# Order of the folded attention weights in a one-core encoder trunk: both key halves first, then all score weights; output-weight steps wait for their own head's values

## The chip, the cores and the metric

One core of one Trainium2 chip runs one launch of the kernel, in float32, with batch 1, 1024 positions and 1024 channels. The metric is the time of one execution on the device in microseconds (us), the median of several runs. PE (TensorE) does the matmuls, ACT (ScalarE), DVE (VectorE) and POOL (GpSimd) the elementwise work; SP (SyncE) only issues DMAs here, and POOL and ACT issue some too.

## The reference, cut to what matters

```python
x = x + rmsnorm(mixer(rmsnorm(x, norm_mix_pre)), norm_mix_post)      # GLA and gated MLP
q = (xn @ w_xq).reshape(B, S, 4, 256)                                # xn = rmsnorm(x, norm_x_pre)
kv = rmsnorm(mem, norm_mem) @ w_xkv                                  # 256 memory tokens
k, v = kv[..., :1024], kv[..., 1024:]                                # 4 heads of 256 each
s = einsum('bshd,bmhd->bhsm', q, k) * 256 ** -0.5
p = softmax(s)
x = x + rmsnorm(einsum('bhsm,bmhd->bshd', p, v) @ w_xo, norm_x_post)
x = x + rmsnorm(swiglu_ffn(rmsnorm(x, norm_ffn_pre)), norm_ffn_post)
```

The kernel folds the attention's projections: since the keys do not depend on the positions, it makes "score weights" `w_xq @ k^T` (1024 x 4*256) and "output weights" `v @ w_xo` (4*256 x 1024) at the start, stores them in DRAM, and later multiplies positions by them. All products are made as three float32r matmuls (high by high, high by low, low by high parts).

## The kernel before

**Chunks, steps, pieces.** The list `CHUNKS` (L77) fixes the order of nineteen blocks of weights. The first eight make the folded weights: `xk` 0 and 1 (keys, two halves of two heads each), `xq` 0 and 1 (score weights of these halves), `xv` 0 and 1 (values), `xo` 0 and 1 (output weights, two halves of the output channels). `STEPS` (L121) is derived from it: a key or value chunk has 4 steps, each making one 128-row tile of all 256 memory tokens with 24 matmuls of 128x256; an `xq` chunk has 8 steps of 12 matmuls of 128x256; an `xo` chunk has 8 steps of 6 matmuls of 128x512. Steps are numbered through: before the change s0 to s3 are `xk` 0, s4 to s11 `xq` 0, s12 to s15 `xk` 1, s16 to s23 `xq` 1, s24 to s31 `xv`, s32 to s47 `xo`, and then the mixer's projections and the rest follow. PE runs the steps in this order, each into one of three PSUM banks in turn (`MM_BANKS`), and `wait_free` makes it wait for the evacuation of the step three back.

**Weights.** Every chunk is loaded in four pieces of 512 KB (p0 to p3 are `xk` 0, and so on) through a ring of three raw buffers. SP issues the load of piece p when piece p-3 has been split. A split is one or two ACT instructions that write the high part (L503 plain, L505 with a gain, used for keys and values) and as many of DVE for the low part (L512, L514). The low part's semaphore `lo_split` is what PE and SP wait for. `SPLIT_AT` (L179 to 190) puts the splits at steps: by default those of a chunk are spread over the chunk before it. The split buffers are two chunks deep, and `slot_free` waits for the chunk two back.

**Evacuation.** A key or value step is copied by ACT (L885, high part) and then by DVE (L1226, low part `kv_lo`), which frees the bank. An `xq` or `xo` step is copied by ACT alone to a staging buffer (L893), and POOL stores it to DRAM (L743).

**The input rows beside it.** The eight 128-row tiles of `x` are normalised and transposed in the same stretch. For a tile: SP loads it (L561), two tiles behind, once tile t-2 is transposed; ACT squares it (L831, two instructions with their accumulator reads, `X_SQUARE`), POOL makes the reciprocal root (L732, L735), DVE scales it (L1151, `X_SCALE`), PE transposes it (L1609, `X_TR`), ACT and DVE write the high and low parts (L871, L1197). These tables go by step *number* (squares at steps 7, 9, 13, 15, 18, 21, 25, 26; scales at 8, 10, 13, 15, 19, 22, 25, 26; transposes before steps 12, 14, 16, 18, 24, 25, 27, 29), and the loads by piece number (`X_BEFORE`: before pieces 4, 5, 15, 16, 18, 19, 23, 24).

**Order inside a step.** Each engine has one in-order queue, written by a loop over the steps. ACT at step n: the transposed tile's high part if there is one (after a key or value step the evacuation of step n-1 comes first), the evacuation of step n-1, the splits of step n, the square. DVE at step n: the low parts of the same, the splits, then the scale of an `x` tile, which waits for POOL. POOL at step n: the root of an `x` tile, then the store of step n.

**PE's own waits.** An `xq` chunk starts only when all four of its pieces are split and the last key step of its half is evacuated:

```python
pe.wait_ge(lo_split, splits(4 * c + 3))
pe.wait_ge(free_dve, free_count(SNO["xk", b, 3], "dve"))
```

`xo` 0 starts (s32) only when the last value step, `("xv", 1, 3)`, is evacuated (L1715, L1716).

Of the kernel before, what the change touches and what calls it, by code (L numbers as in the profile page):

```python
# [45 lines left out]
def build(nc, x, mem, norm_mix_pre, w_in, w_gate_up, b_gate, gla_onorm, sg_ln_g, sg_ln_b,  # L46
          w_spatial, b_spatial, w_out, norm_mix_post, norm_x_pre, norm_mem, w_xq, w_xkv,
          w_xo, norm_x_post, norm_ffn_pre, w_ffn_gu, w_ffn_down, norm_ffn_post, out):
    _, T, D = x.shape
    NM = mem.shape[1]  # L50
    KT, TT, MT = D // P, T // P, NM // P
# [22 lines left out]
    wd_dram = nc.dram_tensor("down_sums", [FP, P, 4, CW], F32, kind="Internal").ap()  # L74


    CHUNKS = [("xk", 0), ("xq", 0), ("xk", 1), ("xq", 1), ("xv", 0), ("xv", 1), ("xo", 0), ("xo", 1),  # L77
              ("qk", 0), ("v", 0), ("g", 0), ("sv", 0), ("u", 0), ("wo", 0), ("wo", 1),
              ("s", 0), ("s", 1), ("o", 0), ("o", 1)]
    CNO = {c: n for n, c in enumerate(CHUNKS)}  # L80
    SRC = {"xk": (w_xkv, 0), "xv": (w_xkv, D), "xo": (w_xo, 0), "qk": (w_in, 0),
           "v": (w_in, OFF_V), "g": (w_in, OFF_G), "sv": (w_in, OFF_SV), "u": (w_in, OFF_U),
           "wo": (w_out, 0), "s": (s_dram, 0), "o": (o_dram, 0)}
    NPIECE = 4 * len(CHUNKS)
    NRAW = 3

    def splits(p):
        return p + 1
# [39 lines left out]
    STEPS = []  # L128
    for name, b in CHUNKS:
        if name in ("xk", "xv"):  # L130
# [10 lines left out]
    SNO = {s: n for n, s in enumerate(STEPS)}  # L141
# [8 lines left out]
    def freed_by(s):  # L150
        return "dve" if s[0] in ("xk", "xv", "q", "a", "wo", "o") else "act"

    def free_count(n, who):
        return sum(freed_by(s) == who for s in STEPS[:n + 1])
# [24 lines left out]
    SPLIT_AT = {n: [] for n in range(len(STEPS))}  # L179
    for c, (name, b) in enumerate(CHUNKS):  # L180
        if c == 0:
            continue
        at = {("xk", 1): [("xq", 0, j) for j in (1, 2, 4, 5)],
              ("xv", 0): [("xq", 1, j) for j in (1, 2, 4, 5)]}.get((name, b))
        if (name, b) == ("o", 1):
            at = [("o", 0, j) for j in range(4)]
        if at is None:
            f, n = FIRST[c - 1], LAST[c - 1] - FIRST[c - 1] + 1
            at = [STEPS[f + (j * n) // 4] for j in range(4)]
        for j, s in enumerate(at):  # L190
            SPLIT_AT[SNO[s]].append(4 * c + j)
# [27 lines left out]
    with ctx:  # L219
# [3 lines left out]
        at = {}  # L223
# [143 lines left out]
        def z_psum(t):  # L367
            return ps[:, (Z, O)[t % 2], 0:KW]
# [15 lines left out]
        def sem(name):  # L384
            return ctx.enter_context(nc.semaphore(name))
# [19 lines left out]
        mm_done, free_act, free_dve = sem("mm_done"), sem("free_act"), sem("free_dve")  # L405
# [47 lines left out]
        def bank(n, w=CW):  # L453
            return ps[:, n % MM_BANKS, 0:w]
# [26 lines left out]
        def piece_gain(p):  # L481
            name, _ = CHUNKS[p // 4]
            if name in ("xk", "xv"):
                return pre["mem"]
            if name in ("qk", "v", "g", "sv", "u"):
                return pre["mix"]
            if name == "wo":
                return pre["gla"] if p % 4 < 2 else None
            return pre["x"] if name == "s" else None
# [44 lines left out]
        def _(sp):  # L534
# [3 lines left out]
            def piece(p):  # L538
                if p >= NRAW:
                    q = p - NRAW  # L540
                    sp.wait_ge(lo_split, splits(q))
                (name, b), j = CHUNKS[p // 4], p % 4
                if name == "xq":
# [1036 lines left out]
        def _(pe):  # L1580
            def three(out_, lhs, rhs, first, last, onto=False):

                (lh, ll), (rh, rl) = lhs, rhs
                nc.tensor.matmul(out_, lh, rh, start=first, stop=False, skip_group_check=onto)  # L1584
                nc.tensor.matmul(out_, lh, rl, start=False, stop=False, skip_group_check=onto)  # L1585
                return nc.tensor.matmul(out_, ll, rh, start=False, stop=last, skip_group_check=onto)  # L1586
# [43 lines left out]
            for n, (kind, b, t) in enumerate(STEPS):  # L1630
# [57 lines left out]
                if kind in ("xk", "xv"):  # L1688
                    if t == 0 and b == 0 and kind == "xk":
                        pe.wait_ge(tr_lo, 2 * (TRNO["mem", 1] + 1))  # L1690
                    for k in range(KT):
                        if t == 0 and k % 2 == 0:
                            pe.wait_ge(lo_split, splits(4 * c + k // 2))
                        fs = slice(t * P, (t + 1) * P)
                        ins = three(bank(n, NM), (w_hi[:, s, k, fs], w_lo[:, s, k, fs]),
                                    (memT_hi[:, k, :], memT_lo[:, k, :]), k == 0, k == KT - 1)
                    ins.then_inc(mm_done, 1)
                elif kind == "xq":

                    if t == 0:  # L1700
                        pe.wait_ge(lo_split, splits(4 * c + 3))
                        pe.wait_ge(free_dve, free_count(SNO["xk", b, 3], "dve"))
                    qv = [w[:, s, :, :].rearrange("p k n -> p (k n)").rearrange("p (f d) -> p f d", f=4)
                          for w in (w_hi, w_lo)]
                    for h in range(2):
                        for f in range(2):
                            fo = 2 * h + f
                            ins = three(bank(n)[:, h * NM:(h + 1) * NM],
                                        tuple(v[:, fo, t * P:(t + 1) * P] for v in qv),
                                        (kv_hi[:, 4 * b + fo, :], kv_lo[:, 4 * b + fo, :]), f == 0, f == 1)  # L1710
                    ins.then_inc(mm_done, 1)
                elif kind == "xo":

                    h, m = divmod(t, MT)
                    if t == 0 and b == 0:  # L1715
                        pe.wait_ge(free_dve, free_count(SNO["xv", 1, 3], "dve"))  # L1716
                    for f in range(2):
                        k = 2 * h + f
                        if t % 2 == 0 and f == 0:
                            pe.wait_ge(lo_split, splits(4 * c + h))  # L1720
                        ins = three(bank(n), tuple(v[:, KT + k, m * P:(m + 1) * P] for v in (kv_hi, kv_lo)),
                                    (w_hi[:, s, k, :], w_lo[:, s, k, :]), f == 0, f == 1)
                    ins.then_inc(mm_done, 1)
                elif kind == "q":
                    pair, hf = divmod(t, 2)
                    if hf == 0 and pair == 0:
                        pe.wait_ge(tr_lo, 2 * (TRNO["x", 7] + 1))
                    for k in range(KT):
                        if t == 0 and k % 2 == 0:
                            pe.wait_ge(lo_split, splits(4 * c + k // 2))  # L1730
                        qs, ts = slice(pair * P, (pair + 1) * P), slice(hf * CW, (hf + 1) * CW)
                        ins = three(bank(n), (w_hi[:, s, k, qs], w_lo[:, s, k, qs]),
                                    (act_hi[:, k, ts], act_lo[:, k, ts]), k == 0, k == KT - 1)
                    ins.then_inc(mm_done, 1)
                elif kind == "a":
                    if t == 0:
                        pe.wait_ge(wa_ready, 1)
                    for k in range(KT):
                        ts = slice(t * CW, (t + 1) * CW)
                        nc.tensor.matmul(bank(n)[0:CHUNK, :], wa[:, k, :], act_hi[:, k, ts], start=(k == 0), stop=False)  # L1740
                        ins = nc.tensor.matmul(bank(n)[0:CHUNK, :], wa[:, k, :], act_lo[:, k, ts],
                                               start=False, stop=(k == KT - 1))
                    ins.then_inc(mm_done, 1)
                elif kind == "k":
                    linear(n, t, KW, KW)

                    if t == 0:
                        pe.wait_ge(small_landed, 16 * 3)
                        pe.wait_ge(free_dve, free_count(SNO["a", 0, 1], "dve"))
                        pe.wait_ge(consts, 7)  # L1750
                    elif t >= 2:
                        pe.wait_ge(z_read, t - 1)
                    nc.tensor.matmul(z_psum(t), aT[0:CHUNK + 1, t * P:(t + 1) * P], wg[0:CHUNK + 1, :],
                                     start=True, stop=True).then_inc(z_done, 1)
                else:
                    first = {"wo": "mix", "s": "xn2", "o": "probs"}.get(kind)
                    if first and b == 0:
                        pe.wait_ge(tr_lo, 2 * (TRNO[first, t] + 1))
                    linear(n, t)
# [119 lines left out]
```

## Time and profile before

| | us |
|---|---|
| median of 3 runs | 1327.23 |
| their range | 1327.18 to 1332.33 |
| the profiled execution, its own time | 1333.67 |
| its span (first to last instruction) | 1331.8 |
| PE busy with matmuls | 1288.9 (97%) |
| ACT / DVE / POOL busy | 543.1 / 741.3 / 216.1 |
| mean granted TensorE clock | 0.991 |

The profiled execution is a run of its own: it lies 6.4 us (0.5%) over the median, and 1.9 us of its time lie outside its span. Busy time on PE is the sum of pipelined matmuls that overlap; the distance from one matmul's start to the next is what it costs.

### The profile page before, as it was taken

The numbers are of one execution on the slowest core, as the hardware profiler recorded it, in microseconds if no ns is written. First come the engines' busy times: TensorE is split into PE (matmuls) and PEld (weight loads), VectorE is DVE, ScalarE is ACT, GpSimd is POOL, SyncE is SP. The second block draws the span as 40 slices with busy tenths as digits, with TensorE's granted clock in tenths as the row PEclk, the third lists the DMA queues.
The fourth block names the chain that finished last, engine by engine and source line by source line (L and its number), as shares of the span: only waits on it lengthen the run. The fifth ranks groups of instructions, "written<-read, shape, count | busy, mean of one in ns | idle before, by whom it ended". The sixth has DMA issues, their size and how long they took to land.

```text
span 1331.8 us, 17044 instructions
## 1 busy us (share of the span) xinstructions
PE 1288.9 (97%) x6409; PEld 1081.5 (81%) x6409; DVE 741.3 (56%) x1111; ACT 543.1 (41%) x1022; POOL 216.1 (16%) x340
## 2 busy tenths in 40 slices
PE   6889999999999999999998999999999999999996
PEld 5888798778888888888876888888888888888885
DVE  4564341336443474454688667666766666655645
ACT  5776142342132363344454333333333334445431
POOL 1222000111000120002110000001555445000012
PEclk9999999999999999999998999999999999999998
DMA  6778221111123111112123555554444457797723
GB/s 235 243 233 266 95 64 48 33 32 48 64 95 111 48 48 44 52 49 95 48 80 144 188 185 214 190 185 177 172 174 166 151 187 246 258 364 233 229 87 118
DMA packets 75777, 189.71 MB, mean 142 GB/s; under 512 B 9456, under 2 KB 10032, under 8 KB 75696
## 3 DMA queue, kind: packets, MB, share of 16 engines
q1 hardware_dynamic: 64128, 151.35, 34.1%
q0 software_dynamic: 11520, 37.27, 7.5%
q8 instruction: 51, 0.84, 0.3%
q14 instruction: 30, 0.25, 0.1%
q10 hardware_dynamic: 48, 0.01, 0.0%
HBM read 137.22 MB, written 51.38 MB: 142 GB/s over the span
## 4 chain that ended last, share of the span: by engine, by line
PE 88%; DVE 3%; DMA 3%; ACT 2%; issue 2%; POOL 1%; DVEq 0%; SPq 0%; ACTq 0%; POOLq 0%
PE ps L1584 28%; PE ps L1586 28%; PE ps L1585 28%; PE ps L1609 2%; DMA tok<-in_x 1%; DVE w_lo L514 1%; DMA wraw<-in_w_ffn_gu 1%; ACT ps L831 1%; PE ps L1683 1%; POOL rstd L735 0%; DMA wsT<-in_b_spatial 0%; ACT w_hi L505 0%; PE ps L1657 0%; DMA raw<-in_w_xkv 0%; DMA score_weights<-stage_a 0%
## 5 line engine op out<-in xcount | busy, mean ns | idle before, releaser
L1584 PE MATMUL ps<-w_hi,act_hi 128*128 128x512 f32 (+1 forms) x704 | 273.4, 388 | 0.0
L1586 PE MATMUL ps<-w_hi,act_lo 128*128 128x512 f32 (+1 forms) x704 | 267.7, 380 | 0.0
L1585 PE MATMUL ps<-w_lo,act_hi 128*128 128x512 f32 (+1 forms) x704 | 267.4, 380 | 0.0
L1586 PEld LDWEIGHTS ps<-w_hi,act_lo 128*128 128x128 f32 x704 | 132.4, 188 | 25.5
L1584 PEld LDWEIGHTS ps<-w_hi,act_hi 128*128 128x128 f32 x704 | 132.5, 188 | 25.2 <-issue 1.5
L1585 PEld LDWEIGHTS ps<-w_lo,act_hi 128*128 128x128 f32 x704 | 132.6, 188 | 23.7
L1585 PE MATMUL ps<-act_lo,w_hi 128*128 128x512 f32 x384 | 149.4, 389 | 0.0
L1358 DVE TENSOR_TENSOR w_lo<-wraw,w_hi 128x512 fp32r<-128x512 f32 x132 | 99.4, 756 | 85.9 <-ACT w_hi L967 85.9
L1584 PE MATMUL ps<-sums_hi,w_hi 128*128 128x512 f32 x352 | 138.4, 393 | 5.0 <-ACT ffn L1019 2.6
L1586 PE MATMUL ps<-sums_hi,w_lo 128*128 128x512 f32 x352 | 138.3, 393 | 0.0
L967 ACT ACTIVATE w_hi<-wraw 128x512 fp32r<-128x512 f32 x132 | 82.6, 628 | 88.2 <-PE ps L1586 75.9
L1584 PE MATMUL ps<-act_hi,w_hi 128*128 128x512 f32 x296 | 115.4, 390 | 0.0
L1586 PE MATMUL ps<-act_hi,w_lo 128*128 128x512 f32 x296 | 115.2, 389 | 0.0
L1364 DVE TENSOR_TENSOR w_lo<-wraw,w_hi 128x1024 fp32r<-128x1024 f32 x53 | 70.6, 1334 | 58.7 <-ACT w_hi L978 58.4
L1584 PE MATMUL ps<-w_hi 128*128 128x512 f32 x264 | 102.7, 389 | 0.0
L1585 PE MATMUL ps<-w_lo,w_hi 128*128 128x512 f32 x264 | 102.7, 389 | 0.0
L1586 PE MATMUL ps<-w_hi,w_lo 128*128 128x512 f32 x264 | 102.7, 389 | 0.0
L514 DVE SCALAR_TENSOR_TENSOR w_lo<-raw,columns,w_hi 128x512 fp32r<-128x512 f32 x96 | 67.6, 748 | 54.6 <-ACT w_hi L505 54.5
L978 ACT ACTIVATE w_hi<-wraw 128x1024 fp32r<-128x1024 f32 x53 | 56.2, 1061 | 70.8 <-PE ps L1586 53.8
L1585 PEld LDWEIGHTS ps<-act_lo,w_hi 128*128 128x128 f32 x384 | 72.1, 188 | 14.9
L1584 PEld LDWEIGHTS ps<-sums_hi,w_hi 128*128 128x128 f32 x352 | 66.6, 189 | 20.4 <-issue 6.5
L1586 PEld LDWEIGHTS ps<-sums_hi,w_lo 128*128 128x128 f32 x352 | 66.9, 190 | 14.0
(242 smaller groups left out, 2199.4 us busy)
## 6 DMA issues: line engine op xcount, KB each, us to landing
wraw<-in_w_ffn_gu SPq DMA_DIRECT2D x44, 512.0 KB, 4.4
hidden_a<-ffn POOLq DMA_DIRECT2D x44, 256.0 KB, 3.4
hidden_s<-ffn POOLq DMA_DIRECT2D x44, 256.0 KB, 2.4
raw<-in_w_in SPq DMA_DIRECT2D x20, 512.0 KB, 3.6
wraw<-hidden_s SPq DMA_DIRECT2D x35, 256.0 KB, 3.5
raw<-in_w_xkv SPq DMA_DIRECT2D x16, 512.0 KB, 5.3
wraw<-down_sums SPq DMA_DIRECT2D x31, 256.0 KB, 4.7
wraw<-in_w_ffn_down SPq DMA_DIRECT2D x27, 256.0 KB, 4.0
```

Source lines behind the costliest of these rows:

```text
L514: last = nc.vector.scalar_tensor_tensor(out=dst(w_lo), in0=r, scalar=g, in1=h, op0=ALU.mult, op1=ALU.subtract)
L831: ins = nc.scalar.activation(junk[:, 0:w], p_, ACT.Square, scale=sc, accum_out=ss[:, s % 2, i:i + 1])
L967: nc.scalar.activation(w_hi[:, 1, n % RING, :], b_of(kind, i), ACT.Copy).then_inc(ring_hi, 1)
L978: nc.scalar.activation(pair_at(m, True), pairs[n % 4], ACT.Copy).then_inc(ring_hi, 2)
L1358: nc.vector.tensor_tensor(w_lo[:, 1, n % RING, :], b_of(kind, i), w_hi[:, 1, n % RING, :].bitcast(F32), ALU.subtract).then_inc(ring_lo, 1)
L1364: nc.vector.tensor_tensor(pair_at(m, False), pairs[n % 4], pair_at(m, True).bitcast(F32), ALU.subtract).then_inc(ring_lo, 2)
L1584: nc.tensor.matmul(out_, lh, rh, start=first, stop=False, skip_group_check=onto)
L1585: nc.tensor.matmul(out_, lh, rl, start=False, stop=False, skip_group_check=onto)
L1586: return nc.tensor.matmul(out_, ll, rh, start=False, stop=last, skip_group_check=onto)
L1609: ins = nc.tensor.transpose(ps[:, bank_, (j % 4) * P:(j % 4 + 1) * P], s, ident[:, :])
L1683: ins = nc.tensor.matmul(sg_psum(t, h), wsT[:, h, :], half[:, t, h * P:(h + 1) * P], start=True, stop=True)
```

## The change

The second and third chunks trade places: `xk` 0, `xk` 1, `xq` 0, `xq` 1 in place of `xk` 0, `xq` 0, `xk` 1, `xq` 1. With it steps s4 to s7 become the second keys and s8 to s15 the first score weights, while s0 to s3 and everything from s16 on keep their numbers; p4 to p7 become key pieces (with gain) and p8 to p11 score pieces (plain). The table of splits is written for the new order: the pieces of `xq` 1 are split at steps 0, 2, 4 and 6 of `xq` 0; those of `xk` 1 and `xq` 0 take the default, one at each step of the chunk before. The one wait of `xo` 0 for the last value step becomes four: the steps of head h wait for the second of the two value tiles of that head. No instruction of work is added or taken away, and no DMA.

```diff
-    CHUNKS = [("xk", 0), ("xq", 0), ("xk", 1), ("xq", 1), ("xv", 0), ("xv", 1), ("xo", 0), ("xo", 1),
+    CHUNKS = [("xk", 0), ("xk", 1), ("xq", 0), ("xq", 1), ("xv", 0), ("xv", 1), ("xo", 0), ("xo", 1),
...
-        at = {("xk", 1): [("xq", 0, j) for j in (1, 2, 4, 5)],
+        at = {("xq", 1): [("xq", 0, j) for j in (0, 2, 4, 6)],
               ("xv", 0): [("xq", 1, j) for j in (1, 2, 4, 5)]}.get((name, b))
...
-                    if t == 0 and b == 0:
-                        pe.wait_ge(free_dve, free_count(SNO["xv", 1, 3], "dve"))
+                    if m == 0 and b == 0:
+                        pe.wait_ge(free_dve, free_count(SNO["xv", h // 2, 2 * (h % 2) + 1], "dve"))
```

## Rows read from the trace of the kernel before

**Rows 1.** The page, parts 1 and 4: busy time, and the chain that ended last.
```profile
PE 1288.9 (97%) x6409; PEld 1081.5 (81%) x6409; DVE 741.3 (56%) x1111; ACT 543.1 (41%) x1022; POOL 216.1 (16%) x340
PE 88%; DVE 3%; DMA 3%; ACT 2%; issue 2%; POOL 1%; DVEq 0%; SPq 0%; ACTq 0%; POOLq 0%
```

**Rows 2.** PE's waits, 0 to 110 us: waiter, releaser, us in total, times, longest.
```profile
PE ps L1584 <- DVE kv_lo L1226: 4.7, 2, 3.7
PE ps L1584 <- DVE w_lo L514: 2.6, 1, 2.6
PE ps L1609 <- DVE tok L1151: 2.2, 2, 1.2
PE ps L1584 <- ACT stage_a L893: 1.2, 2, 0.7
```

**Rows 3.** PE in order of time, 30 to 111 us: start us, length us, instruction, idle before.
```profile
30.18 0.28 PE L1585 MATMUL ps<-memT_lo,w_hi 128*128 128x256 f32 x1
30.30 0.28 PE L1586 MATMUL ps<-memT_hi,w_lo 128*128 128x256 f32 x1
31.60 0.36 PE L1584 MATMUL ps<-kv_hi,w_hi 128*128 128x256 f32 x1 [1.02 <-DVE kv_lo L1226]
43.18 1.03 PE L1609 MATMUL ps<-ident,tok 128*128 128x128 f32 x8
44.87 0.39 PE L1584 MATMUL ps<-memT_hi,w_hi 128*128 128x256 f32 x1 [0.65 <-ACT stage_a L893]
57.35 1.04 PE L1609 MATMUL ps<-ident,tok 128*128 128x128 f32 x8
62.08 0.36 PE L1584 MATMUL ps<-kv_hi,w_hi 128*128 128x256 f32 x1 [3.69 <-DVE kv_lo L1226]
109.10 0.28 PE L1586 MATMUL ps<-memT_hi,w_lo 128*128 128x256 f32 x1
110.36 0.47 PE L1584 MATMUL ps<-w_hi,kv_hi 128*128 128x512 f32 x1 [0.98 <-DVE kv_lo L1226]
```

**Rows 4.** ACT and DVE in order of time, 28 to 62 us.
```profile
28.02 1.05 ACT L503 ACTIVATE w_hi<-raw 128x1024 fp32r<-128x1024 f32 x1
29.10 1.22 DVE L512 TENSOR_TENSOR w_lo<-raw,w_hi 128x1024 fp32r<-128x1024 f32 x1 [0.52 <-ACT w_hi L503]
38.71 0.60 ACT L893 ACTIVATE stage<-ps 128x512 f32<-128x512 f32 x1
52.57 0.60 ACT L831 ACTIVATE ps<-tok 128x512 f32<-128x512 f32 x1 [3.20 <-DMA tok<-in_x]
54.36 1.08 ACT L871 ACTIVATE act_hi<-ps 128x512 fp32r<-128x512 f32 x2
55.13 0.75 DVE L1151 TENSOR_SCALAR tok<-tok,rstd 128x1024 f32<-128x1024 f32 x1 [4.50 <-POOL rstd L735]
60.85 0.75 DVE L1151 TENSOR_SCALAR tok<-tok,rstd 128x1024 f32<-128x1024 f32 x1 [0.84 <-POOL rstd L735]
61.52 0.42 DVE L1226 TENSOR_TENSOR kv_lo<-ps,kv_hi 128x256 fp32r<-128x256 f32 x1
```

**Rows 5.** Loads issued at 44.7, 49.0, 67.6 and 26.6 to 36.6 us: issue, then landing time.
```profile
L561 SPq DMA_DIRECT2D tok<-in_x x1: 432/432/432, 44.7 to 44.7; - x1
DMA to landing us min/median/max: 7.9/7.9/7.9
...
DMA to landing us min/median/max: 6.7/6.7/6.7
...
DMA to landing us min/median/max: 3.8/3.8/3.8
...
DMA to landing us min/median/max: 3.9/4.5/4.9
```

**Rows 6.** Stretches: PE, PEld, DVE, ACT, POOL busy us, granted clock, DMA share, GB/s.
```profile
63.30:66.60 3.30, 3.30 (x17) 3.30 (x17) 0.60 (x1) 1.82 (x3) 0.63 (x1) 0.50 0.54 207
66.60:72.00 5.40, 5.27 (x45) 5.07 (x43) 3.52 (x6) 4.34 (x10) 0.69 (x2) 1.00 0.72 240
120.00:130.00 10.00, 10.00 (x48) 8.29 (x47) 4.84 (x7) 8.25 (x15) 3.46 (x7) 1.00 0.98 340
```

**Rows 7.** PE's waits, 110 us to the end: waiter, releaser, us, times, longest.
```profile
PE ps L1657 <- DVE state L1348: 2.9, 3, 1.0
PE ps L1584 <- ACT ffn L1019: 2.6, 1, 2.6
```

## Prediction, made before the changed kernel was run

> **What bounds the kernel now.** The page comes first: PE is busy for 97% of the span and holds 88% of the chain that ended last [rows 1]. The change adds and removes no instruction, so all it can move is PE's idle time and PE's clock. The second view is therefore PE's waits up to 110 us, where the reordered chunks lie: 4.7 us for the low half of keys (two waits), 2.6 us for a split, 2.2 us for scaled tiles of `x`, 1.2 us for two evacuations [rows 2]. The third is PE in order of time, which puts these waits at their places: 1.02 us before s4, 0.65 us before s12, 3.69 us before s16, and outside that window 0.98 us before s32 [rows 3]. The last view is the windows with the granted clock: after the 3.69 us pause the clock stood at 0.50, which is 1.2 of 2.4 GHz, for 3.3 us [rows 6]. So some 6 us are in reach altogether, and the question is which of these waits go and which come back under another name.
>
> **Part 1, keys before score weights, up to s8.** A matmul of 128x256 costs 0.12 us, start to start [rows 3], so a chunk of 96 costs 11.52 us. Now s3's last matmul starts at 30.30 and s4 starts at 31.60, 1.18 us later than it could, because a score step needs the keys that were just made. In the new order s4 is a key step: it needs only p4's split, and its later matmuls p5 to p7. Their splits carry a gain and cost some 0.5 us more each than the plain ones, but p7's had its high part at 28.02 and its low part done at 30.32 [rows 4]; even at 31 it is ahead of the point where s4 wants it, 30.42 + 18 x 0.12 = 32.6. The 1.18 us go, and the second keys end at 30.42 + 11.52 = 41.94.
>
> s8 then needs all of p11. Its split sits at s7, behind the evacuation of s6, which PE ends at 39.06: about 0.5 us for evacuating s6, 1.05 for the high part, 1.25 for the low part [rows 4] give 41.9. p11 is issued when p8 is split, near 33.4, and would have to land after 39.5 to be late; loads of that stretch took 3.9 to 4.9 us [rows 5], so it lands near 38. The stall before s8 is 0.1 to 0.3 us. I take s8 at 42.1.
>
> **Part 2, s8 to s16, where the work gets dense on ACT.** Four steps of 1.44 us bring PE to 47.86, tile 0's transposes take 0.9 us, s12 starts at 48.75, tile 1's transposes are at 51.65, s15 ends at 55.3. In these 13.2 us ACT has eight evacuations at 0.6, four plain splits at 1.05, squares of tiles 1, 2, 3 at some 1.6, and two tiles' high parts at 1.08 [rows 4]: 4.8 + 4.2 + 4.8 + 2.2 = 16 us. Before, four of these evacuations were key tiles, at 0.4, and PE's stretch was longer. ACT becomes what s16 waits for, through one chain that is queued behind a load:
>
> - SP may load tile 2 only after tile 0 is transposed, near 49.0 (before: 44.7). That is the cost of moving the transposes by their step number behind two slower key steps.
> - Tile 2 landed 7.9 us after its issue before, with two pieces and several stores in flight; the same kind of load took 3.8 us when little was in flight [rows 5]. In the new order p14 is issued near 41.9 and has landed when tile 2 is issued, and three stores have been issued since s8, where five had been. I take 4.6 us, nearer to the quiet row since no piece lies ahead: landed at 53.6. Both ends stay for the range.
> - ACT then squares it to 55.2, writes tile 1's high part to 56.2, evacuates s13 to 56.8, and does p15's high part to 57.8 (p15, issued at 49.4 and landed by 56.1 even at the 6.7 us of its row [rows 5], is not what it waits for). DVE does tile 2's scale, tile 1's low part and p15's low part to 59.4.
>
> PE transposes tile 2 at 57.0, and s16 starts at 59.5. It starts at 62.08 now, so 2.5 us are gained where PE's own idle time suggests over 5: the waits for `kv_lo` (1.0 and 3.7) and for s9's evacuation (0.65) are gone, and in place of the 3.7 stand two pauses of 1.7 before and after the transposes of tile 2, for `w_lo` of p15 at the last. Nothing is free in it: if tile 2 landed at once, ACT, which evacuates s12 until 52.2, would get there 1.4 us earlier and no more. The wait that goes before s16 was of the same root: DVE's low part of s15 at 61.52 stood behind the scale of tile 3 at 60.85 [rows 4]. A score step has no DVE evacuation, so that scale now blocks only tile 2's low part, which PE wants at no earlier point than s25.
>
> **The clock.** In 63.3 to 66.6 the clock was 0.50 and a matmul cost 0.213 in place of 0.12; 15 of them lost 1.4 us [rows 6]. The new stretch from 55.3 to 59.5 has 3.4 us of idle and 0.8 us of transposes, so I assume the same loss behind it and no net change. The Trainium skill ("TensorE: Matmul & The Clock Gate", Part 4: PE-mode transpose) says that a transpose does not count as activity for the clock gate as a matmul does; by this rule the new pause is as one without the transposes and the loss stays, as assumed; the trace has no pause that would part the two.
>
> **From s16 to s31** step numbers, splits, squares and loads stand as before, and each engine takes up the chain in the same order: ACT's late evacuation before s21, the wait for tile 6, the 2.6 us for p23's split [rows 2]. They hang on PE's transposes and on splits, all of which move up together. I give them zero change; if loads land 1 us sooner or later in this ring, they move by about that, since tile 7 and p23 are issued one behind the other.
>
> **Part 3, s32.** It waits 0.98 us for the low half of s31; from s31's last matmul at 109.10 to s32 at 110.36 are 1.26 us where 0.2 would do [rows 3]. With the change s32 wants s25's tile, which is long there. s34 wants s27's and s36 s29's, also there; s38 wants s31's, which is evacuated 1 us after s31 ends, and s38 comes six steps of 1.36 us later. So nothing is late in its place: 1.05 us gained. Its cover is also what comes next: from 120 to 130 the DMA engines are 98% busy [rows 6], but the last piece of the first mixer chunk has about 2 us of margin before PE wants it.
>
> **Does it last?** After 110 us PE waits for the recurrence's state, for evacuations and scales, never for a load [rows 7], so what is gained by 110 us moves the end.
>
> **Sum.** 2.5 + 1.05 = 3.55 us. The profiled execution took 1333.67 us, so its like would take 1330.1; it lay 6.4 us over the median of the runs shown, 1327.23, and against that the sum gives 1323.7.
>
> **Rivals.**
> - *The load eats it.* If tile 2 needs its 7.9 us again, ACT gets it at 56.9 and s16 starts at 62.8, 0.7 later than now. For it: stores and loads share the engines, and the stores of both halves now follow each other. Against it: nothing of SP's is ahead of it. Only part 3 would be left: 1326.9. The Trainium skill ("DMA: Bandwidth & Descriptors", Issuing engines are not separate DMA queues) says that loads of SP and stores of POOL run on the same engines and interleave. By this rule the stores of s8 to s11 sit in tile 2's way; by the 7.9 us row that would be this rival's time.
> - *The clock loss goes too.* If the transposes between the two pauses hold the clock, or each pause of 1.7 us is too short to drop it (that of 1.02 us before s4 dropped nothing), 1.4 us more are gained: 1322.3. With a load of 3.8 us as well: 1321.5.
> - *Slower than before: the score steps starve PE and its clock falls for good.* ACT has 16 us of work for 13.2 us of PE. If PE pauses at every other step and the clock falls to 0.50 within the score steps, each matmul there costs 0.093 more. It turns the gain of 3.55 into a loss from 38 matmuls on; all 192 would cost 17.9 and give 1341. Against it: three banks lie between the engines, and by the sum above ACT is only behind from s13 on. A middle case, half of them, gives 1332.7.
> - *It does nothing that counts.* If p11 lands after 39.5, PE waits before s8 what it waited before s4. That needs over 6 us for a load where 4.9 was the most [rows 5]. 1325 then.
>
> **How the numbers follow.** The forecast case has a chance of 0.55, the load rival 0.17, the clock rival 0.18, the starving one 0.05, the last one 0.05. I predict 1323.7. The clock rival with a fast load ends at 1321.5, the load rival at 1326.9; with 1 to 2 us at each side for how well a median of few runs repeats (the runs before span 5 us), the range is 1319.8 to 1328.0. Faster by over 0.5% (6.6 us, about what a measurement of this kernel can tell from no change) needs both favourable ends and some us more of the waits after s16: 0.09. Slower by over 0.5% is the starving case at half or more: 0.04. Within 0.5%: 0.87.
>
> **What would show it.** Right: no pause before s4; s8 within 0.3 us of s7's end; s16 near 59.5, released by `w_lo` and not by `kv_lo`; s32 right behind s31; the same waits between s21 and s31, 2.5 us earlier; 0.50 in the clock for some 3 us behind s16. Wrong: PE pausing in s9 to s12, tile 2 landing before 52.5 or after 56, p15 landing after 57, or a shift at s32 that is not there at the end.

## The result, and the profile after

| | before | changed |
|---|---|---|
| median, us | 1330.45 (12 runs, 1327.18 to 1332.33) | 1326.85 (12 runs, 1325.48 to 1328.92) |
| ratio, 95% interval | | 0.9977 (0.9969 to 0.9986) |
| profiled execution, own time and span, us | 1333.67, 1331.8 | 1328.92, 1326.9 |

The changed kernel is faster by 3.1 us (1.9 to 4.1 by the interval; 3.6 by the two medians). Nine more runs of the kernel before put its median at 1330.45 where the first three had 1327.23. Two of the kernels below (tile 7 late; the old order with tiles 3 and 7 late) had one slow execution each, 2172.89 us at a mean granted clock of 0.559 and 1445.99 us at 0.848, and every ratio leaves such executions out.

The page of the changed kernel, part 1 and the chain by engine, against [rows 1]:
```profile
PE 1287.1 (97%) x6409; PEld 1080.1 (81%) x6409; DVE 737.9 (56%) x1111; ACT 543.6 (41%) x1022; POOL 216.3 (16%) x340
PE 90%; DVE 3%; DMA 2%; ACT 2%; issue 2%; POOL 1%; DVEq 0%; SPq 0%; ACTq 0%; POOLq 0%
```
The same work, and a slightly larger share of PE in the chain (90% for 88%). PE's waits, 0 to 110 us, of the changed kernel, against [rows 2] (waiter, releaser, us in total, times, longest):
```profile
PE ps L1584 <- DVE w_lo L514: 2.8, 2, 2.6
PE ps L1609 <- DVE tok L1151: 2.5, 3, 1.1
PE ps L1584 <- issue: 1.2, 1, 1.2
PE ps L1584 <- ACT stage_a L893: 0.6, 1, 0.6
```
The 4.7 us for `kv_lo` are gone and one of the two waits for an evacuation with them. New is a third wait for a scaled tile (0.58) and 1.2 us that the view puts down to nothing; below it turns out to be the split of p15. PE in order of time, the changed kernel, against [rows 3]:
```profile
28.83 0.28 PE L1586 MATMUL ps<-memT_hi,w_lo 128*128 128x256 f32 x1
28.95 0.28 PE L1584 MATMUL ps<-memT_hi,w_hi 128*128 128x256 f32 x1
...
40.43 0.28 PE L1586 MATMUL ps<-memT_hi,w_lo 128*128 128x256 f32 x1
40.56 0.35 PE L1584 MATMUL ps<-kv_hi,w_hi 128*128 128x256 f32 x1
...
54.61 1.06 PE L1609 MATMUL ps<-ident,tok 128*128 128x128 f32 x8 [0.58 <-DVE tok L1151]
56.89 0.35 PE L1584 MATMUL ps<-kv_hi,w_hi 128*128 128x256 f32 x1 [1.22 <-issue]
...
91.92 0.58 PE L1584 MATMUL ps<-memT_hi,w_hi 128*128 128x256 f32 x1 [2.59 <-DVE w_lo L514]
...
104.91 0.28 PE L1586 MATMUL ps<-memT_hi,w_lo 128*128 128x256 f32 x1
105.03 0.40 PE L1584 MATMUL ps<-w_hi,kv_hi 128*128 128x512 f32 x1
```
No pause before s4 (28.95), none before s8 (40.56) and none before s32 (105.03). s16 starts at 56.89, 5.19 us earlier than in [rows 3]. Not all of that is the change: by s4's start this execution was 2.65 us ahead, of which 1.2 are the pause before s4. The rest, 1.5, lies ahead of anything that was changed: s0 starts at 15.47 in place of 16.06, and from about 20 us on the matmuls are 0.12 us apart, where it took until about 22 us before. So 3.7 us of the 5.2 are the change's (1.2 before s4, 2.5 between s4 and s16).

What s16 waits for, ACT and DVE of the changed kernel in order of time, against [rows 4]:
```profile
51.15 0.60 ACT L831 ACTIVATE ps<-tok 128x512 f32<-128x512 f32 x1 [0.69 <-DMA tok<-in_x]
...
52.66 1.09 ACT L871 ACTIVATE act_hi<-ps 128x512 fp32r<-128x512 f32 x2
53.63 0.60 ACT L893 ACTIVATE stage_a<-ps 128x512 f32<-128x512 f32 x1
54.10 1.07 ACT L503 ACTIVATE w_hi<-raw 128x1024 fp32r<-128x1024 f32 x1
...
55.57 1.22 DVE L512 TENSOR_TENSOR w_lo<-raw,w_hi 128x1024 fp32r<-128x1024 f32 x1
```
Tile 2 lands, ACT squares it, writes tile 1's high part, evacuates s13 and then makes p15's high part; DVE's low part ends at 56.79 (55.57 + 1.22), and s16 starts at 56.89. The landing of tile 2 after its issue at 47.4, against the 7.9 us of [rows 5], and of p15:
```profile
DMA to landing us min/median/max: 3.7/3.7/3.7
...
DMA to landing us min/median/max: 4.6/4.6/4.6
```
The granted clock (third number from the right), changed kernel, against [rows 6]:
```profile
57.30:60.50 3.20, 3.20 (x17) 3.20 (x17) 1.82 (x3) 2.74 (x7) 1.49 (x3) 0.50 1.04 415
60.50:66.00 5.50, 5.50 (x48) 5.50 (x48) 3.60 (x7) 4.52 (x10) 1.08 (x2) 1.00 0.97 353
94.90:98.20 3.30, 3.30 (x18) 3.30 (x17) 2.11 (x3) 2.03 (x3) 0.00 (x0) 0.52 0.48 163
115.75:125.75 10.00, 10.00 (x48) 8.25 (x46) 4.32 (x6) 7.63 (x15) 3.22 (x6) 1.00 0.97 340
```
The clock is at 0.50 for 3.2 us behind s16 as it was before. It is also low behind the pause in s28 (at 91.92), until 98.2, longer than in the kernel before: from the end of that pause to s31's last matmul it took 12.99 us, and 11.77 before. So the stretch from s16 to s31, for which the prediction had no change, gave 1.0 us back in this pair of executions (48.02 us from s16 to s31's last matmul, 47.02 before). At s32 the changed kernel is 3.9 us ahead, the 1.5 at the start not counted: 1.2 before s4, 2.5 up to s16, less 1.0, and 1.1 before s32. PE's waits behind 110 us, against [rows 7]:
```profile
PE ps L1584 <- ACT ffn L1019: 4.4, 1, 4.4
PE ps L1657 <- DVE state L1348: 2.9, 3, 1.0
...
PE ps L1584 <- ACT stage_b L893: 0.2, 1, 0.2
```
The 4.4 us for L1019 stand against 2.6 in [rows 7], but this wait does not go with the order: it was 3.0 us with the order alone and 4.2 with the wait alone. From s32 to the end of the span it took 1221.9 us, and 1221.4 before: nearly all of what is gained by s32 is there at the end.

### The profile page after: what moved, and what is told of

It reads as the page before. It is cut to its first block, busy times and chain, and to the rows that moved or that the text cites. A ratio compares the mean times of both kernels' runs of the same rounds, so it can differ in the third digit from the quotient of the medians.

```text
span 1326.9 us, 17044 instructions
## 1 busy us (share of the span) xinstructions
PE 1287.1 (97%) x6409; PEld 1080.1 (81%) x6409; DVE 737.9 (56%) x1111; ACT 543.6 (41%) x1022; POOL 216.3 (16%) x340
## 4 chain that ended last, share of the span: by engine, by line
PE 90%; DVE 3%; DMA 2%; ACT 2%; issue 2%; POOL 1%; DVEq 0%; SPq 0%; ACTq 0%; POOLq 0%
PE ps L1584 29%; PE ps L1586 28%; PE ps L1585 28%; PE ps L1609 3%; DMA tok<-in_x 1%; DVE w_lo L514 1%; DMA wraw<-in_w_ffn_gu 1%; PE ps L1683 1%; ACT ps L831 1%; DMA wsT<-in_b_spatial 0%; POOL rstd L735 0%; PE ps L1657 0%; DMA score_weights<-stage_a 0%; DVE w_lo L1358 0%; ACT w_hi L505 0%
## 5 line engine op out<-in xcount | busy, mean ns | idle before, releaser
L514 DVE SCALAR_TENSOR_TENSOR w_lo<-raw,columns,w_hi 128x512 fp32r<-128x512 f32 x96 | 67.6, 748 | 51.8 <-ACT w_hi L505 51.6
```

The source lines that it names most:

```text
L514: last = nc.vector.scalar_tensor_tensor(out=dst(w_lo), in0=r, scalar=g, in1=h, op0=ALU.mult, op1=ALU.subtract)
```

## The experiments

The theory after the result: three pauses are shorter (before s4, before s16, before s32), and the one before s16 is set by a chain on ACT that starts with the landing of tile 2. The rivals: that this pause had nothing to do with the order of the chunks; that the wait at s32 gives nothing; that the clock, not the pauses, makes the difference.

### The order alone, and the wait alone

```diff
 # order alone: the changed kernel with
-                    if m == 0 and b == 0:
-                        pe.wait_ge(free_dve, free_count(SNO["xv", h // 2, 2 * (h % 2) + 1], "dve"))
+                    if t == 0 and b == 0:
+                        pe.wait_ge(free_dve, free_count(SNO["xv", 1, 3], "dve"))
 # wait alone: the kernel before with the opposite edit
```

> The new order and its table of splits, with the old single wait of s32 for the last value step. Theory (the parts add up): no pause before s4, s16 some 3.8 us earlier against s4's start than in the kernel before, and the 1.0 us pause before s32 back. The whole gain of 3.1 to 3.6 us less 1.05: 2.0 to 2.6 us under the kernel before, ratio near 0.9983. Rival (what is gained at s16 is given back by s31, and only the wait at s32 counts): no difference to the kernel before.

> The old order, with only the wait of the output-weight steps changed to that of their own head. Theory: s32 starts 1.0 us earlier against s31's last matmul, and the end moves by 1.0 us (1329.4 where the kernel before has 1330.45). Rival: the next thing is late instead (an evacuation in the output weights' steps, or a piece of the mixer's first chunk under the full DMA engines at 120 to 130 us) and the end moves by 0.5 us or less.

> The changed kernel itself, once more, beside the others of this call. Where the order alone came out 4.0 us under the kernel before and the wait alone at nothing, the whole change should come out at 0.9970 to 0.9977 of the kernel before, and not below the order alone. Theory (the wait at s32 saves 1.05 us there, some of which goes again within the output weights' steps): within 0.8 us of the order alone. Rival (the wait costs): 1 us or more above the order alone again.

Measured against the kernel before: order alone 0.9970 (0.9958 to 0.9982), wait alone 0.9999 (0.9988 to 1.0009), the whole change again 0.9968 (0.9956 to 0.9979). The order is the whole of what can be measured: 4.0 us (2.4 to 5.6), where 2.0 to 2.6 were expected of it. The whole change comes to 4.2 us here, where the first comparison had 3.1. No experiment takes the pause before s4 away by itself; its share of 1.2 us rests on the profile. The wait alone shows nothing. In its profile it does what it should; PE at s32, with the old order and the new wait:
```profile
106.51 0.28 PE L1586 MATMUL ps<-memT_hi,w_lo 128*128 128x256 f32 x1
106.63 0.40 PE L1584 MATMUL ps<-w_hi,kv_hi 128*128 128x512 f32 x1
```
0.12 us from the start of s31's last matmul to s32, where [rows 3] has 1.26. So the prediction's term was right at its place and is not seen in the time. It was measured once more with a third change around it:

```diff
 # the changed kernel with tile 7 a step later (below) and the old wait
+                    if t == 0 and b == 0:
+                        pe.wait_ge(free_dve, free_count(SNO["xv", 1, 3], "dve"))
```

> The changed kernel with tile 7 a step later and with the old single wait at s32. It measures the new wait once more, in another surrounding: the wait alone brought nothing that was measured (0.9999), and the order without it was no slower than the order with it. Theory (0.8 to 1.05 us is saved at s32, and two comparisons missed it in their scatter): 0.8 to 1.0 us above tile 7 late with the new wait, ratio near 0.9951. Rival (what s32 saves is lost behind it): ratio 0.9944 again, and in the profile the shift of PE's start of 1.1 us at s32 is gone by the end of the output weights.

Measured: 0.9942 (0.9929 to 0.9955), against 0.9944 (0.9931 to 0.9957) with the new wait. The profile has the old pause, PE's waits from 95 to 135 us:
```profile
PE ps L1584 <- DVE kv_lo L1226: 1.0, 1, 1.0
```
The rival's price holds and its reason does not show: the output weights took as long with either wait (from s32 to the next transpose on PE 10.91 us with the new one and 10.97 with the old one), so the shift of 1.1 us was still there. Over all twelve profiled executions, the time from s32 to the end was 1221.0 to 1222.5 us in the seven that have the new wait (1221.5 on average) and 1221.0 to 1221.5 in the five that have the old one (1221.3). By the profiles most of the 1.1 us is kept; in the medians it is not seen, and it lies within the interval of each single comparison. Whether it is saved stays open.

### The pause before s16 in the old order

```diff
 # the kernel before with
-    X_SQUARE = dict(zip((7, 9, 13, 15, 18, 21, 25, 26), range(TT)))
-    X_SCALE = dict(zip((8, 10, 13, 15, 19, 22, 25, 26), range(TT)))
+    X_SQUARE = dict(zip((7, 9, 13, 16, 18, 21, 25, 26), range(TT)))
+    X_SCALE = dict(zip((8, 10, 13, 16, 19, 22, 25, 26), range(TT)))
```

> The old order and the old waits; only tile 3's square and scale are moved from step 15 to step 16. It asks whether the 3.69 us pause before s16 belonged to the order of the chunks or to the queue order of one tile. Theory (the pause was DVE's low part of s15 queued behind tile 3's scale): the high part of s15 comes near 57.5 in place of 59.0, its low part behind p15's near 60.0 in place of 61.5, s16 starts near 60.6 in place of 62.08, 1.5 us gained, with no chunk moved. Rival (the pause is set by ACT's work and loads whatever the queue order): s16 stays at 62 or moves by under 0.5 us, and the time does not change.

Measured: 0.9982 (0.9971 to 0.9992), 2.4 us (1.1 to 3.9). DVE and PE before s16, old order with tile 3 a step later:
```profile
57.68 0.42 DVE L1226 TENSOR_TENSOR kv_lo<-ps,kv_hi 128x256 fp32r<-128x256 f32 x1
```
```profile
58.25 0.35 PE L1584 MATMUL ps<-kv_hi,w_hi 128*128 128x256 f32 x1 [0.38 <-DVE kv_lo L1226]
```
The 3.69 us pause of [rows 3] is 0.38 us. DVE's low part of s15 is no longer behind the scale of tile 3. A square and a scale moved by one step, with no chunk moved, give more than half of what the whole change gives. The pause was one of queue order, and the new order of the chunks is one of two ways around it. Counted from s4, s16 came 3.0 us earlier where 1.5 were expected; about 1.4 of it is tile 2, which took 6.2 us to land in this execution and 7.9 in the one before. Of the gain 1.06 us come back as a wait for tile 3's scale, ahead of the transposes before s18.

### What s16 waits for in the new order

```diff
 # the changed kernel with
-    X_BEFORE = dict(zip((4, 5, 15, 16, 18, 19, 23, 24), range(TT)))
+    X_BEFORE = dict(zip((4, 5, 16, 17, 18, 19, 23, 24), range(TT)))
-        at = {("xq", 1): [("xq", 0, j) for j in (0, 2, 4, 6)],
+        at = {("xq", 1): [("xq", 0, j) for j in (0, 2, 4, 5)],
```

> The changed kernel, with the load of p15 ahead of tile 2's in SP's queue (x tiles 2 and 3 before pieces 16 and 17) and p15's split one step earlier (step 5 of the first score weights). Theory (in the changed kernel s16 waits for p15's split, which ACT does behind tile 1's high part and the evacuation of s13): s16 then waits for tile 2's transposes alone and starts some 1.3 us earlier; and as the pause is cut up and shorter, the clock loss of 1.4 us behind it may go: 1.3 to 2.7 us under the changed kernel. Rival (tile 2's landing sets s16, p15 is beside it): under 0.3 us.

Measured: 0.9970 (0.9959 to 0.9981), no different from the changed kernel: neither the 1.3 us nor the 2.7 us expected. ACT and then PE, with p15 loaded first:
```profile
53.61 0.60 ACT L831 ACTIVATE ps<-tok 128x512 f32<-128x512 f32 x1 [1.67 <-DMA tok<-in_x]
```
```profile
57.08 1.86 PE L1609 MATMUL ps<-ident,tok 128*128 128x128 f32 x8 [2.52 <-DVE tok L1151]
58.59 0.56 PE L1584 MATMUL ps<-kv_hi,w_hi 128*128 128x256 f32 x1
```
With p15's split out of the way, s16 follows the transposes without a pause, so the split was what it had waited for. But tile 2, issued at 48.0, took 5.6 us to land where it had taken 3.7, ACT waited 1.67 us for it, and the transposes came 2 us later, s16 1.2 us later, against s4. So both halves of the chain are there, the landing and the queue on ACT, and the landing is what the sum has to get right. Why it grew is not shown: p15, issued 4.0 us before the tile, had 0.5 us left to land, and with it out of the way p16 followed the tile where p15 had before.

### The pause in s28

```diff
 # the changed kernel with
-    X_SQUARE = dict(zip((7, 9, 13, 15, 18, 21, 25, 26), range(TT)))
-    X_SCALE = dict(zip((8, 10, 13, 15, 19, 22, 25, 26), range(TT)))
+    X_SQUARE = dict(zip((7, 9, 13, 15, 18, 21, 25, 27), range(TT)))
+    X_SCALE = dict(zip((8, 10, 13, 15, 19, 22, 25, 27), range(TT)))
```

> The changed kernel, with tile 7's square and scale moved from step 26 to step 27, behind p23's split. Theory (the 2.6 us pause in s28 is p23's split queued on ACT behind a square that waits for tile 7's load): p23's high part starts near 85.5 in place of 88.4, s28 runs through, and with the pause goes the clock loss behind it: 3 to 4.5 us under the changed kernel, ratio to the kernel before 0.9945. Rival (tile 7 is then late for its transposes before s29, and the pause moves there): under 1 us.

Measured: 0.9944 (0.9931 to 0.9957), against 0.9968 for the changed kernel beside it: 3.2 us. ACT in the changed kernel (its first profile), where the square of tile 7 waits for its load with p23's split behind it:
```profile
85.64 0.60 ACT L831 ACTIVATE ps<-tok 128x512 f32<-128x512 f32 x1 [2.97 <-DMA tok<-in_x]
...
88.39 1.35 ACT L505 ACTIVATE w_hi<-raw,columns 128x512 fp32r<-128x512 f32 x2
```
ACT with tile 7 a step later:
```profile
85.95 1.33 ACT L505 ACTIVATE w_hi<-raw,columns 128x512 fp32r<-128x512 f32 x2
87.18 0.60 ACT L831 ACTIVATE ps<-tok 128x512 f32<-128x512 f32 x1
```
p23's split comes first and the square after it, with no idle time ahead of either. PE's wait for `w_lo` in 0 to 115 us falls from 2.8 us to this:
```profile
PE ps L1584 <- DVE w_lo L514: 0.3, 1, 0.3
```
In the old order both moves together:

> The old order and the old waits, with tile 3's square and scale a step later (2.3 us gained by itself) and tile 7's as well. Theory (both pauses are queue order on ACT and DVE around one tile's load, whatever the order of the chunks): the two gains add, 2.3 + 3 to 4.5 us, ratio 0.9950 to 0.9960. Rival: tile 7's move brings nothing in the old order, ratio 0.9982 as for tile 3 alone.

Measured: 0.9960 (0.9946 to 0.9975). That is tile 3's 0.9982 and another 2.9 us, so the pause in s28 does not depend on the order of the chunks either; and the old order with four numbers changed is no slower than the changed kernel (0.9968).

### The clock

```diff
 # the changed kernel, in s16 behind tile 2's transposes, and in s28 ahead of k == 6
+                        for _ in range(9):
+                            nc.tensor.matmul(bank(n, NM), memT_hi[:, 0, 0:P], memT_hi[:, 0, :],
+                                             start=True, stop=True)
...
+                            for _ in range(18):
+                                nc.tensor.matmul(bank(n)[:, NM:2 * NM], memT_hi[:, 0, 0:P], memT_hi[:, 0, :],
+                                                 start=False, stop=False, skip_group_check=True)
```

> The changed kernel, with matmuls that nothing reads put into two of PE's pauses: 9 of 128x256 between tile 2's transposes and s16 (1.1 us), and 18 within s28 ahead of p23's part (2.2 us). No wait is changed. Theory (the clock falls because PE pauses, and the fall costs 1.4 us behind s16 and 0.6 to 2 us behind s28 where it happens): the clock stays at 1.00 through both places and the median falls by 1 to 2 us against the changed kernel. Rival (the clock's falls in this stretch don't hang on these pauses, or the matmuls delay PE as much as they save): no difference, or up to 1 us slower.

Measured: 0.9958 (0.9945 to 0.9972), beside 0.9968 (0.9956 to 0.9979) for the changed kernel, 1.1 us by the medians; the intervals overlap. Windows 55 to 60 and 88 to 94 us, first of the changed kernel run beside it and then with the extra matmuls:
```profile
55.00:60.00 5.00, 3.78 (x32) 3.57 (x31) 2.90 (x5) 4.26 (x11) 1.85 (x4) 1.00 0.97 330
88.00:94.00 6.00, 4.11 (x27) 3.91 (x26) 4.81 (x9) 2.72 (x6) 0.00 (x0) 0.82 0.27 89
```
```profile
55.00:60.00 5.00, 4.32 (x35) 4.15 (x36) 3.69 (x6) 4.94 (x11) 2.02 (x4) 1.00 0.96 317
88.00:94.00 6.00, 6.00 (x54) 6.00 (x52) 5.29 (x9) 3.48 (x7) 0.38 (x1) 1.00 0.19 70
```
With the extra matmuls the clock stays at 1.00 in both places. But the changed kernel beside it also kept 1.00 behind s16 this time, after the same pause as in its first profile, where 3.2 us at 0.50 followed (from s16 to the next transposes 4.44 us then, 2.95 now). The last run puts the 9 matmuls before s16 on top of tile 7's move, which leaves no pause in s28:

> The changed kernel with tile 7's square and scale a step later, and 9 matmuls of 128x256 that nothing reads between tile 2's transposes and s16. With tile 7 late alone the ratio was 0.9944, and its profiled execution still showed the clock's fall behind s16. Theory (a fall there costs 1.4 us in some of the executions): another 0.7 to 1.4 us, ratio 0.9934 to 0.9940. Rival (the extra matmuls only save what they themselves cost, and what the two sets brought before lay in s28): ratio 0.9944 as before.

Measured: 0.9931 (0.9916 to 0.9946), 1322.28 us, the fastest of all; beside it stood the kernel with tile 7 late and the old wait, at 1323.90. It beats the kernel before by 9.2 us and the changed kernel by 4.9 us, each by its ratio to the kernel before. What the 9 matmuls add to tile 7's move (0.9944) is not shown: the interval holds the 0.9931 to 0.9940 that the theory gives and the 0.9944 of its rival.

So the rival that the clock and not the pauses makes the difference is not settled in full. The order alone removes 3.7 us of pauses up to s16 and measured 4.0 us, with no fall of the clock behind s16 or s28 in its profile; whether the clock also falls less often in the new order, twelve profiles don't show.

## Why the prediction was right or wrong

**The size of the change** was forecast at 3.55 us and came out at 3.1 (1.9 to 4.1); the likeliest class, within 0.5% of the kernel before, holds, and the interval shows that the gain is a real one. **The level** is the step that failed: 1323.7 was the three-run median less the sum, and against the 1330.45 of twelve runs it would claim 6.7 us, twice what was measured. The step "against that the sum gives 1323.7" took a median of three that lay 3.2 us low, although the profiled execution stood 6.4 us above it and the three spanned 5 us. The range held the 1326.85 only because it was drawn wide. From 1330.45 the same sum of 3.55 would give 1326.9, which is what was measured; how much of that is luck, the parts show.

**Part 1** was right: no pause before s4 and none before s8 (0.12 us from start to start), for the reason given.

**Part 2** had the mechanism and not the size. The chain to s16 is the one predicted, link by link: tile 2, square, tile 1's high part, s13, p15's split. Its first term was mis-sized: tile 2's landing was taken at 4.6 us and measured 3.7, 3.6 and 3.6 in three profiles of the changed kernel and of the order alone, the end that the quiet row of [rows 5] had. Counted from s4 on and with the pause before s4, 3.7 us were gained there and not 2.5. About 0.9 of the 1.2 between the two is this landing; the rest is its issue, 0.1 us sooner than forecast, and overlaps of ACT's instructions that the sum counted in full. "Nearer to the quiet row" should have been the quiet row, as the argument itself said that nothing lay ahead.

**Part 3** was right at its place (0.12 in place of 1.26) and missing in the time. **From s16 to s31** zero was forecast, and in the pair of profiles 1.0 us was lost, mainly by a longer stretch of low clock behind the pause in s28. Part 2 too small by 1.2 and this term too large by 1.0 (or, by the medians, part 3 by about as much) made the sum look better than it was. That is luck.

**The reading of [rows 2]** was incomplete in one point. The 3.69 us were put down to the order of the chunks, while the text itself named the cause, the scale of tile 3 ahead of s15's low part. That this can be moved alone, for 2.4 us, follows from the same rows and was not said.

**The clock.** "The same loss behind it and no net change" fitted the first profile and is not a property of the kernel: of its two profiles one shows the fall behind s16 and the other does not. Over all twelve profiles it fell there in six: in both with a pause of 3.7 to 3.9 us, in the one with 2.52 us ahead of the transposes, and in three of the five with about 0.5 us ahead of them and 1.22 behind. It did not fall in the two of the old order with 0.38 us or none that the view lists, nor in the two with the extra matmuls. The rival "the clock loss goes too" was posed as a question of how the pause is cut up; with the same cut both answers came, so this alone does not decide it. That it makes part of the scatter between runs is likely, as a fall costs 1.5 us behind s16 and 1.6 to 2.8 behind s28, and is not shown.

**The rivals.** The load rival fell with the 3.7 us landing. The rule cited there from the Trainium skill ("DMA: Bandwidth & Descriptors", Issuing engines are not separate DMA queues) would have had the stores in the way. They did overlap: the store that POOL issued at 46.6 us landed 2.6 us later, while tile 2 was on its way from 47.4 to 51.1, and the tile still landed in 3.7. The starving rival did not come: there is no pause in s9 to s12. The rule on transposes and the clock (the Trainium skill, "TensorE: Matmul & The Clock Gate", PE-mode transpose) was not tested: pauses with the transposes in the middle were followed by a fall in some profiles and not in others.

## What to carry to other kernels

When PE waits for an engine that has been idle, look at what stands ahead of the release in that engine's queue: twice here it was the work of another tile (for tile 7 a square that waited for its own load, for tile 3 work that ACT had come to late, behind tile 2's load), and moving it by one step gave 2.4 and about 3 us, together no less than reordering the weights. Take the duration of a moved load from the row with the same traffic ahead of it, not from the average of the loads around, and keep a range even so: with the same two pieces ahead, tile 2 took 5.7 to 8.1 us. And a forecast of a third of a per cent needs more than three runs under its level: here the baseline's error was as large as the effect.

## What was not expected of the hardware

The granted clock after one and the same pause before s16 fell to 0.50 for 3.2 us in one profile of the changed kernel and stayed at 1.00 in the other. In s28 the length of the pause did not decide it either: the clock fell after pauses of 1.89, 2.59, 2.60 and 2.71 us, and stayed at 1.00 after one of 2.43 (the order alone), 1.75 and 1.14. The stretch behind the pauses of 2.43 (order alone) and of 1.89 us (the second profile of the changed kernel):
```profile
91.50:95.00 3.50, 3.45 (x29) 3.45 (x30) 2.82 (x5) 1.94 (x4) 0.00 (x0) 1.00 0.54 167
```
```profile
91.00:95.00 4.00, 4.00 (x22) 4.00 (x23) 2.53 (x5) 1.73 (x4) 0.00 (x0) 0.61 0.58 183
```
And the landing of 512 KB (tile 2) was 3.6 to 3.9 us in each of the seven profiles of the new order in which SP had nothing in flight ahead of it, 5.6 in the one in which a piece had 0.5 us left to land, and 5.7 to 8.1 in the four of the old order with two pieces ahead.
